# Moving the down-bias products of a mixture of experts from behind the experts to in front of them

**Profiler page.** The page is one execution under the profiler, slowest core; times in us unless marked ns, Lnnn a source line. Parts: engine busy times, 40 slices in busy tenths (PEclk is TensorE's granted clock), DMA queues, the critical chain, the costliest instruction groups (busy, mean ns, idle before and its releaser), DMA issues.

```text
span 2198.2 us, 26140 instructions
## 1 busy us (share of the span) xinstructions
PE 2094.4 (95%) x9664; PEld 1322.2 (60%) x9665; DVE 568.9 (26%) x1247; ACT 402.1 (18%) x765; POOL 6.6 (0%) x24
## 2 busy tenths in 40 slices
PE   8988899999999999999998898999999999999999
PEld 6677333333343343333333766878888886878888
DVE  4633111111111111111111276121000792220001
ACT  4431111111111111111111122120000132220000
POOL 0000000000000000000000000000000000000000
PEclk9998899999999999999999899999999999999999
DMA  8244699999999989999999523324444423324420
GB/s 323 87 168 175 245 422 422 422 422 422 398 357 410 422 353 363 421 422 422 422 422 422 219 95 134 138 92 144 150 150 152 170 96 116 133 96 153 151 79 20
DMA packets 78301, 562.24 MB, mean 256 GB/s; under 512 B 8832, under 2 KB 9216, under 8 KB 10144
## 3 DMA queue, kind: packets, MB, share of 16 engines
q1 hardware_dynamic: 77328, 554.94, 63.5%
q0 software_dynamic: 912, 6.42, 0.7%
HBM read 557.14 MB, written 4.19 MB: 255 GB/s over the span
## 4 chain that ended last, share of the span: by engine, by line
PE 79%; DMA 13%; DVE 4%; ACT 2%; issue 1%; SPq 0%; DVEq 0%; ACTq 0%
PE bank L421 31%; DMA ring<-in_stream 13%; PE bank L747 12%; PE bank L1039 7%; PE bank L766 6%; PE bank L718 3%; PE bank L700 3%; PE bank L796 3%; DVE B L2030 2%; PE bank L732 2%; PE bank L559 2%; PE bank L816 1%; ACT B L1107 1%; PE bank L709 1%; PE bank L1060 1%
## 5 line engine op out<-in xcount | busy, mean ns | idle before, releaser
L421 PE MATMUL bank<-xn,ring 128*128 128x256 f32 x2272 | 499.6, 381 | 12.1 <-DVE xn L1730 7.5
L421 PEld LDWEIGHTS bank<-xn,ring 128*128 128x128 f32 x2272 | 432.4, 191 | 75.3 <-issue 8.9
L747 PE MATMUL bank<-ring,B 128*64 128x512 f32 x1920 | 431.9, 599 | 22.6 <-DMA ring<-in_stream 20.5
L1107 ACT ACTIVATE B<-bank 128x512 f32<-128x512 f32 (+4 forms) x293 | 152.4, 530 | 1219.4 <-PE bank L421 429.4
L747 PEld LDWEIGHTS bank<-ring,B 128*64 128x64 f32 x1920 | 130.9, 137 | 301.5 <-issue 229.4
L766 PE MATMUL bank<-ring,B 128*64 128x512 f32 x960 | 212.6, 595 | 0.0
L1039 PE MATMUL bank<-B,ring 128*128 128x256 f32 x704 | 155.2, 379 | 0.0
L1039 PEld LDWEIGHTS bank<-B,ring 128*128 128x128 f32 x704 | 133.8, 190 | 18.2
L766 PEld LDWEIGHTS bank<-ring,B 128*64 128x64 f32 x960 | 66.3, 137 | 125.0 <-issue 125.0
L1817 DVE TENSOR_TENSOR B<-bank,mbias 128x512 f32<-128x512 f32 x34 | 23.5, 692 | 406.4 <-PE bank L732 406.4
L421 PE MATMUL bank<-B,ring 128*128 128x256 f32 x512 | 111.6, 380 | 1.9 <-ACT B L1107 1.4
(11 more groups left out here) (304 smaller groups left out, 1412.4 us busy)
## 6 DMA issues: line engine op xcount, KB each, us to landing
ring<-in_stream SPq DMA_DIRECT2D x524, 1024.0 KB, 15.5
mem_kv<-ring POOLq DMA_DIRECT2D x2, 1024.0 KB, 6.9
B<-mem_kv POOLq DMA_DIRECT2D x2, 1024.0 KB, 6.0
xT<-in_x SPq DMA_DIRECT2D x1, 1024.0 KB, 5.1
ring<-in_mem SPq DMA_DIRECT2D x1, 1024.0 KB, 18.3
mem_kv<-xg POOLq DMA_DIRECT2D x1, 1024.0 KB, 4.5
xg<-mem_kv POOLq DMA_DIRECT2D x1, 1024.0 KB, 5.3
out_y<-xT SPq DMA_DIRECT2D x4, 256.0 KB, 2.3
```

The costliest lines, as they stand in the source:

```text
L421: mm = pe.matmul(dst[:, m, :], tile(u, m * C + k), rhs[:, k, :], start=(k == 0), stop=(k == C - 1))
L747: mm = pe.matmul(PS[4 + kind][NARROW * h:NARROW * (h + 1), :], xs[:, k % 4, NARROW * (k // 4):NARROW * (k // 4 + 1)], ring[:, expert_slot( ...
L1107: return act.activation(out_, in_, fn, **kw)
```

**Starting point.**

| | before |
|---|---|
| time, median of 3 runs | 2197.97 us (2197.59 to 2198.74) |
| the profiled execution's own time | 2200.09 us |
| its span | 2198.2 us |
| TensorE busy | 2094.4 us (95%) |
| VectorE busy / ScalarE busy | 568.9 us (26%) / 402.1 us (18%) |
| chain that ended last, share by engine | TensorE 79%, DMA 13%, VectorE 4%, ScalarE 2%, issue 1% |
| mean granted clock of TensorE | 0.987 |

**Reference program.**

```python
def moe_ffn(xn, w_router, b_router, w_gate, b_gate, w_up, b_up, w_down, b_down):
    ...
    logits = (xf @ w_router + b_router).astype(jnp.float32)
    top_v, top_i = lax.top_k(logits, TOP_K)
    gates = jax.nn.softmax(top_v, axis=-1).astype(xn.dtype)
    ...
    def expert_block(args):
        xb, e = args
        g = xb @ w_gate[e] + b_gate[e]
        u = xb @ w_up[e] + b_up[e]
        g = jnp.minimum(g, SWIGLU_LIMIT)
        u = jnp.clip(u, -SWIGLU_LIMIT, SWIGLU_LIMIT)
        glu = g * jax.nn.sigmoid(SWIGLU_ALPHA * g)
        return ((u + 1.0) * glu) @ w_down[e] + b_down[e]
    ...
    y_rows = y_rows * row_gate[:, None]
    out = jax.ops.segment_sum(y_rows, row_tok, num_segments=T + 1)[:T]

x = x + moe_ffn(rms_norm(x, norm2_g[l]), ...)
return rms_norm(x, final_g)
```

**Change tried.** The eight products of `bd` with `GT` move in front of the loop: four ahead of `pick_tokens(0, 0)`, two between it and `turn_tokens(0, 0)`, two behind that. The scatter of the last expert now closes the accumulation and signals each bank when both of its chunks are complete.

```diff
             most = pe.value_load(flag[0:1, 0:1], min_val=0, max_val=T)
+            def down_bias(chunks):
+
+                for c in chunks:
+                    pe.matmul(PS[c // 2][:, (c % 2) * T:(c % 2 + 1) * T], bd[:, c * P:(c + 1) * P], GT[:, :],
+                              start=False, stop=False, skip_group_check=True)
+
+            def last_scatter(n):
+
+                pe.wait_ge(M["y_ready"], n + 1)
+                pe.wait_ge(M["selT_ready"], n + 1)
+                pe.wait_ge(M["y_zero"], n + 1)
+                for c in (0, 4, 1, 5, 2, 6, 3, 7):
+                    rows = slice(NARROW * (c // 4), NARROW * (c // 4 + 1))
+                    mm = pe.matmul(PS[c // 2][:, (c % 2) * T:(c % 2 + 1) * T],
+                                   yS[rows, (c % 4) * P:(c % 4 + 1) * P], selgT[rows, :], start=False,
+                                   stop=True, skip_group_check=True)
+                    if c in (1, 3, 7):
+                        mm.then_inc(S["moe_mm"], 2 if c == 7 else 1)
+
+            pe.wait_ge(S["bd_loaded"], 16)
+            down_bias((0, 1, 2, 3))
             pick_tokens(0, 0)
+            down_bias((4, 5))
             turn_tokens(0, 0)
+            down_bias((6, 7))
             with pe.If(most < WIDE + 1):
...
-                pe.wait_ge(M["y_ready"], E + 1)
-                pe.wait_ge(M["selT_ready"], E + 1)
-                scatter_halves(E, 0)
-                scatter_halves(E, 1)
+                last_scatter(E)
             with pe.Else():
...
-                pe.wait_ge(M["y_ready"], E * BLOCKS + 1)
-                pe.wait_ge(M["selT_ready"], E * BLOCKS + 1)
-                scatter_halves(E * BLOCKS, 0)
-                scatter_halves(E * BLOCKS, 1)
-
-            pe.wait_ge(S["bd_loaded"], 16)
-            for c in range(C):
-                mm = pe.matmul(PS[c // 2][:, (c % 2) * T:(c % 2 + 1) * T], bd[:, c * P:(c + 1) * P], GT[:, :],
-                               start=False, stop=True, skip_group_check=True)
-                if c % 2:
-                    mm.then_inc(S["moe_mm"], 1)
-
+                last_scatter(E * BLOCKS)
```

**Outcome.** New time over old: 0.9982, so close to no change.

The changed kernel takes 2196.91 us (median of 20 runs, 2190.25 to 2200.04), the kernel before 2199.15 us beside it (2196.23 to 2206.7): a ratio of 0.9982 over all runs, 95% interval 0.9973 to 0.9990. By that ratio it is some 4 us faster, by its interval 2 to 6. The two medians alone are 2.2 us apart, the two means 3.7. The profiled execution took 2199.62 us, its span is 2197.8 us. Three lines of its page: span, busy time of TensorE, and the queue that brings code (packets, MB, share).

A forecast was written before the change was run, and what follows sets the result against it. The prediction took TensorE to bound both changed places, ahead of the first expert and behind the experts. Its terms, -5.7 us behind and +1.1 us in front, summed to -4.6 us, giving 2193.4 us, range 2190 to 2197.

The forecast's parts named there:

- a gain of over 0.2%: Whole kernel: the outcome called faster, chance 0.50, against 0.42 for within 0.2% and 0.08 for slower.
- The front: Ahead of the first expert: moved products cost 3.4 us at half clock, some 2.3 come back, net loss 1.1 us.
- most of the loss comes back: First expert: some 2.3 of 3.4 us return, as the busier TensorE should be at full clock by then.
- The other products: Ahead of the loop: the next four products lose 1.1 us (1.8 against 0.7); the last four fit into 1.99 us idle.
- The tail: Behind the experts: 7.4 us of products go, worth only 3.5 if the clock returns at the same moment; 5.7 us taken.
- both pauses behind the experts: After the last scatter: pauses of 4.17 and 3.85 us look like the program's own and should stay, at the same times.
- The experts: From the first expert's end to the last's: the prediction's sum held no term for this stretch.
- the way to a slower kernel: Front: clock returns no earlier, new pauses of about 4 us among moved products; about 2202 us, slower given 0.08.
- The early signals: Behind the last scatter: ScalarE and VectorE prepare the next unit's inputs during the pauses and should not hold it up.

**Why the prediction came out right in total, and wrong in two of its steps.**

The prediction was 2193.4 us, 4.6 us less than before, in a range of 2190 to 2197: 1.1 us lost in front of the experts and 5.7 us won behind them. Measured were 2196.91 us against 2199.15, a ratio of 0.9982 (0.9973 to 0.9990) or some 4 us. It gave the larger chance (0.50) to a gain of over 0.2%; the gain is 0.18%, and its interval reaches to both sides of that bound. The changed kernel's median lies 0.1 us inside the range, which was counted from a kernel before that measured 1.2 us more in the later comparison. That the total came out near is luck: the tail gained 6.7 us more than was put down for it, and the experts lost 5.0 us for which no term stood.

The main cause of the measured gain: the tail behind the experts, from the end of the last one to a fixed product of the next projection, became 12.4 us shorter (31.31 to 18.93 us). 5.4 us of it left with a pause of TensorE for its own code, and 7.0 us with the bias products; both figures include time at half clock that left too. 5.0 us were lost again in a new pause for code at the end of the first expert, which the longer code in front brought about. The kernel before, with no product moved and only the code behind its experts shifted by 16 instructions, took 2196.74 us against 2200.44 (ratio 0.9987, 0.9979 to 0.9996): within the intervals, as much as the whole change.

- **The front: right in the net, by two sizes that were both too large.** Its forecast was that the first four products delay the picking of tokens by 2.3 us at half clock, and that most of the loss comes back as TensorE is sooner at full clock. The picking began 2.25 us later (228.74 against 226.49 us). The clock was back at about 231.7 us instead of 238.7, and the first expert ended 0.74 us later; the forecast was 1.1. The other products cost less than forecast: at the start of the loop the delay was 1.73 us, not 3.4, and of it 1.0 us came back, not 2.3.
- **The tail: the term came out at more than double.** The forecast took both pauses behind the experts, 4.17 and 3.85 us, for the program's own that should stay, and so put the tail's gain at 5.7 us; it measured 12.4. The trace of before had the sign: between the second and the third of eight equal products TensorE stands 3.85 us, with no engine named as the cause. With no product moved, 16 never-executed instructions ahead of that code took the second pause away, and 5.4 us with it. Between that kernel's tail (25.94 us) and the changed one's (18.93 us) lie 7.0 us, the worth of the products themselves. The forecast had 3.5 us for them at full clock and 7.4 at most. By estimate the 7.0 us are those 3.5 and 3.4 of clock: TensorE works 10.2 us at half clock in the one tail and 3.4 us in the other. That last part varies: with a single signal behind the last scatter the half clock lasted 6.8 us, and the tail took 19.75 us.
- **The experts: a step that was missing.** The sum had no term for them. A pause of 5.77 us at the end of the first expert, and half clock behind it, made the second expert take 36.02 us instead of 27.30. New pauses stood in the prediction only as the way to a slower kernel, and at another place: among the moved products, where none came. The kernel before, with 32 instructions that only wait in place of the products, shows the same pause (5.83 us); the changed kernel with its loop a whole packet of code from its old place, or 208 instructions from it, has none. Of the 8.7 us, 5.0 are left at the last expert, since from expert 6 on the kernel before waits for weights and the changed one catches up.
- **The early signals: right that they don't limit.** ScalarE and VectorE prepared the next projection's inputs during TensorE's pause. With a single signal at the end, ScalarE began 0.9 us later and TensorE still stood 4.17 us: no loss could be measured (ratio 0.9970, 0.9959 to 0.9981).

How the pauses come about: what the runs show is that the pauses follow the place of TensorE's code, whatever it computes. Each of the 14 such pauses in the eight traces has exactly one packet of 16 KB of the instruction queue q8 in it. The rest is argued from the packets' times. Behind the experts TensorE jumps over the code of a branch not taken, to a packet of code that isn't loaded, and stands for 4.2 to 4.4 us. In the kernel before the jump's target lies 8 records (four matmuls with their weight loads) ahead of the end of that packet, so that the next one has to be waited for as well: 3.85 us. With the code behind the experts moved by a whole packet, 256 instructions, TensorE again stands after the same 8 records. At the end of the first expert TensorE jumps over the code for experts with many tokens. Where q8's packet came 127 to 231 trace records of TensorE into that expert no pause followed; where it came at 96 to 108, or only at 13 with the next one not until the end, one of 5.1 to 5.8 us did. A rule for which places are free promised no pause with the loop 128 instructions from its old place, and one of 5.22 us came; why 13 is not free stays argued.

The Trainium skill, on the page "Runtime: NRT & Kernel Launch", section "Instruction fetch mechanics", says that engines take their code in blocks of 16 KiB, one after the other, and that a taken branch out of what is loaded must wait for a fetch of its target. By that rule the pauses are such waits; this trace agrees, with q8's packets at 1208.8 and 1214.7 us in the two pauses of before (1207.22 to 1211.39 and 1213.36 to 1217.21 us).

What stays open: the stages add up to 6.7 us and the ratio says 4. In the profiled execution of the changed kernel 5.3 us of the lead were lost by 1398 us, where TensorE ran partly at half clock, and in the one profiled before they were not. The profiled execution of the changed kernel, at 2199.62 us, is the third longest of its twenty; the one of before lies near the middle of its own. In the eight traces that stretch, from the same product of the next projection on, takes 162.1 to 162.2 us where TensorE is at half clock for 3.4 us of it, 163.0 to 164.3 us with 6.8 to 10.2 us, and 167.5 to 167.9 us with 17.1 us. So the loss goes with the clock, and it isn't fixed: the changed kernel with a single signal took 163.0 us there. But the two traces without the loss are the two with the long tail, the kernel before and the same with its loop moved by 32 instructions. Whether an earlier arrival makes the loss likelier, or chance does, eight executions don't tell.

**What to carry to other kernels.**

Suspect a load of code in a pause without a named cause in the middle of equal instructions, look for the instruction queue's packet in it, and price it apart from the work around it: it can leave, or come, with a change of a few instructions anywhere ahead. Where code is moved across a loop with a branch, look at the first iteration and at the loop's exit before believing the difference of two times: here 5.4 us of the gain and 5.0 us of the loss had nothing to do with what the moved products compute. Fillers in a branch never taken move the code behind it at no executed cost, and so tell the place of the code from its work.

**What the runs showed of the hardware.**

- A pause for code cost 3.9 to 5.8 us each while the DMA engines moved 410 to 421 GB/s, and behind the first expert up to 3 us more in half clock (36.02 us for the second expert, of which 5.77 are the pause, against 27.30); the packet itself took about 1 us, and began 0.8 to 2.3 us after TensorE had stopped.
- After its first passes the loop's code stayed: no packet of q8 between 300 and 1200 us, over some 30 experts of both kinds.
- An instruction of TensorE that only waits, on semaphores already reached, took about 0.11 us: 223 such records of the trace lie between 164.7 and 188.9 us in the changed kernel with 448 waits put ahead of one of TensorE's waits.
